# A transformer block on eight cores: resident weights later in the queue, the first MLP-up rows by token halves, halo sums and first casts moved

### What is the reference?

```python
def rmsnorm(x, g):
    inv = lax.rsqrt(jnp.mean(x * x, axis=-1, keepdims=True) + EPS)
    return x * inv * g

# x (4, 2048, 4096) float32, D_FF = 16384, CONV_WIDTH = GMLP_WIDTH = 2048
h = x
xn = rmsnorm(h, mix_norm_g)
proj = jnp.einsum('bsd,de->bse', xn, w_in)               # 10240 columns
b_gate, c_gate, h_in, u, v = jnp.split(proj, split_points, axis=-1)
y_a = short_conv_mixer(b_gate, c_gate, h_in, conv_w)     # causal, 3 taps: needs 2 tokens of halo
y_b = chunked_spatial_gating(gelu(u), gelu(v), spatial_w, spatial_b)
y = concatenate([rmsnorm(y_a, conv_out_norm_g), rmsnorm(y_b, gmlp_out_norm_g)])
h = h + jnp.einsum('bse,ed->bsd', y, w_out)
xn = rmsnorm(h, mlp_norm_g)
a = jnp.square(jax.nn.relu(jnp.einsum('bsd,df->bsf', xn, w_up)))
h = h + jnp.einsum('bsf,fd->bsd', a, w_down)
return rmsnorm(h, final_norm_g)
```

### What does the change do?

The number of warm-up products on TensorE goes from 20 to 44, and a first ScalarE activation stands beside them. The chunks 4 and 5 of x move from GpSimd's queue to SyncE's, behind the first weights, and GpSimd's first load waits until these weights have landed (`B_fb`) where it waited for chunk 2 of x. The squares of chunks 0 to 3 move from VectorE to ScalarE, behind the casts of the first weights. The halo's scaling and squares come after the token half of the second piece, its sum after that of the fourth. The first two rows of MLP up run as first half of both, then second half of both. The load of `wlx` stands after the fifth weight tile of the last full block. In the tail the mean square over seven of the eight column blocks is formed ahead of the last, and the last scalings go in single blocks of columns.

```diff
-NWARM = 20
+NWARM = 44
...
@@ -421,8 +421,13 @@
                 writes=[B_fa[k]])
         P.dma("sp", s_misc["wb"], lambda e: e.dma_start(out=fst[0], in_=order[0][:, 2048:4096]),
               writes=[B_fb])
+        xload(4)
+        xload(5)
+        P.wait("pool", B_fb.w)
         P.dma("act", s_misc["xh"], lambda e: e.dma_start(out=xhs, in_=xh), writes=[B_xhs])
         P.dve(lambda e: e.memset(ones_f[:], 1.0), writes=[B_const])
+        P.act(lambda e: e.activation(out=stat[:, 63:64], in_=ones_f[:, 0:1], func=AF.Square),
+              reads=[B_const], writes=[Buf("pre")])
         warm = ones_f[:].bitcast(BF16)
         P.pe([lambda e: e.matmul(pst[7][:, 0:256], lhsT=warm[:, 0:128], rhs=warm, start=True, stop=True)
               for _ in range(NWARM)], reads=[B_const], writes=[B_ps[7]])
...
-        later = ["x4", "x5", "v1", "x6", "x7", "u1"]
+        later = ["v1", "x6", "x7", "u1"]
...
@@ -454,35 +459,32 @@
             a, b = xst[k % 8]
             P.act(lambda e: e.activation(out=XT[:, k, 2:2 + TOK], in_=a, func=AF.Copy, scale=g1[:, k:k + 1]),
                   reads=[b, B_pcol], writes=[B_XT[k]])
-            s_, bs = sqx[k % 8]
-            if k == 0:
-                P.dve(lambda e: e.tensor_tensor(out=sqacc, in0=a, in1=a, op=ALU.mult), reads=[b], writes=B_sqa)
-            else:
-                if k < 4:
-                    P.dve(lambda e: e.tensor_tensor(out=s_, in0=a, in1=a, op=ALU.mult), reads=[b], writes=[bs])
-                else:
-                    P.act(lambda e: e.activation(out=s_, in_=a, func=AF.Square), reads=[b], writes=[bs])
-                P.dve(lambda e: e.tensor_tensor(out=sqacc, in0=sqacc, in1=s_, op=ALU.add),
-                      reads=[bs] + B_sqa, writes=B_sqa)
             if k < 4:
                 P.dve(lambda e: e.tensor_copy(out=slots[0][:, k * 512:(k + 1) * 512],
                                               in_=fst[1][:, k * 512:(k + 1) * 512]),
                       reads=[B_fa[k]], writes=[B_s0[k]])
-            if k == 2:
-                P.wait("pool", b.w)
+            s_, bs = sqx[k % 8]
+            if k == 0:
+                P.act(lambda e: e.activation(out=sqacc, in_=a, func=AF.Square), reads=[b], writes=B_sqa)
+            else:
+                P.act(lambda e: e.activation(out=s_, in_=a, func=AF.Square), reads=[b], writes=[bs])
+                P.dve(lambda e: e.tensor_tensor(out=sqacc, in0=sqacc, in1=s_, op=ALU.add),
+                      reads=[bs] + B_sqa, writes=B_sqa)
             if k >= 4:
                 pump(k + 8)
 
         def misc_loads():
             P.dma("pool", s_misc["spw"], lambda e: e.dma_start(out=WmT, in_=sp_w), writes=[B_wm])
 
-        def halo():
+        def halo_dve():
             P.dve(lambda e: e.tensor_tensor(
                 out=XT[:, :, 0:2], in0=xhs.rearrange("p (c h) -> p c h", h=2),
                 in1=g1.unsqueeze(2).to_broadcast([128, 32, 2]), op=ALU.mult),
                 reads=[B_xhs, B_pcol], writes=B_XTh)
             P.dve(lambda e: e.tensor_tensor(out=sqh, in0=xhs, in1=xhs, op=ALU.mult),
                   reads=[B_xhs], writes=[B_sqh])
+
+        def halo_sum():
             bnk, bb = bank()
             mm(bnk, 0, 64, [(ones_f[:], sqh)], [B_sqh, B_const], bb)
             P.dve(lambda e: e.reduce_sum(out=inv_bc[:, 0:2],
...
@@ -523,8 +525,10 @@
                        [B_XT[k0 + k], B_s0[k] if q == 0 else B_s1[0] if q == 1 else bsl], bb, k == 0, k == n - 1)
                     if k == n - 1:
                         gather(bnk, bb, t, q)
-            if q == 2:
-                halo()
+            if q == 1:
+                halo_dve()
+            if q == 3:
+                halo_sum()
             if q == 3:
                 misc_loads()
             if q == 4:
...
@@ -799,25 +803,36 @@
                 out=a[:, 0:n, :], in_=a_d[c0:c0 + n].rearrange("c p t -> p c t")),
                 reads=B_ad[c0:c0 + n], writes=[b])
 
-        for f in range(DFF // 128):
-            sl, bsl = take()
+        def up_piece(f, p, sl, bsl):
             at, bat = aT[f % 3]
+            s = slice(p * 512, (p + 1) * 512)
+            bnk, bb = bank()
+            cuts = [0, 28, 32] if f < 2 else [0, 32]
+            for k0, k1 in zip(cuts, cuts[1:]):
+                mm(bnk, 0, 512, [(sl[:, kc * 128:(kc + 1) * 128], X2[:, kc, s]) for kc in range(k0, k1)],
+                   [bsl] + [B_X2[kc][t] for kc in range(k0, k1) for t in range(p * 4, p * 4 + 4)],
+                   bb, k0 == 0, k1 == KC)
+            r_, br = rr[p]
+            P.act(lambda e: e.activation(out=r_, in_=bnk[:], func=AF.Relu), reads=[bb], writes=[br])
+            P.act(lambda e: e.activation(out=at[:, s], in_=r_, func=AF.Square), reads=[br], writes=[bat])
+
+        def up_store(f):
+            at, bat = aT[f % 3]
+            P.dma("sp", s_aT[f % 3], lambda e: e.dma_start(out=a_d[f], in_=at), reads=[bat], writes=[B_ad[f]])
+
+
+        w0, w1 = take(), take()
+        for p in range(2):
+            up_piece(0, p, *w0)
+            up_piece(1, p, *w1)
+        up_store(0)
+        up_store(1)
+        for f in range(2, DFF // 128):
+            w = take()
             for p in range(2):
-                s = slice(p * 512, (p + 1) * 512)
-                bnk, bb = bank()
-                cuts = [0, 28, 32] if f == 0 else [0, 32]
-                for k0, k1 in zip(cuts, cuts[1:]):
-                    mm(bnk, 0, 512, [(sl[:, kc * 128:(kc + 1) * 128], X2[:, kc, s]) for kc in range(k0, k1)],
-                       [bsl] + [B_X2[kc][t] for kc in range(k0, k1) for t in range(p * 4, p * 4 + 4)],
-                       bb, k0 == 0, k1 == KC)
-                r_, br = rr[p]
-                P.act(lambda e, bnk=bnk, r_=r_: e.activation(out=r_, in_=bnk[:], func=AF.Relu),
-                      reads=[bb], writes=[br])
-                P.act(lambda e, r_=r_, s=s, at=at: e.activation(out=at[:, s], in_=r_, func=AF.Square),
-                      reads=[br], writes=[bat])
-            P.dma("sp", s_aT[f % 3], lambda e, f=f, at=at: e.dma_start(out=a_d[f], in_=at),
-                  reads=[bat], writes=[B_ad[f]])
-            if f == 2:
+                up_piece(f, p, *w)
+            up_store(f)
+            if f == 4:
                 for b in range(4):
                     acc_load(b)
             if f == 16:
...
@@ -848,7 +863,7 @@
                     mm(bnk, 0, 512, [(a[:, fc, t * 128:(t + 1) * 128], sl[:, fc * 512:(fc + 1) * 512])
                                      for fc in range(n)], [bsl, ba], bb)
                     down_tile(bnk, bb, t, b)
-                if f == nb - 1 and b == 0:
+                if f == nb - 1 and b == 4:
                     for i in range(2):
                         P.dma("pool", s_wlx[i], lambda e, i=i: e.dma_start(
                             out=wlx[:, i * 4096:(i + 1) * 4096], in_=w_lst[4 + i]), writes=[B_wlx[i]])
...
@@ -930,7 +945,16 @@
             bnk, bb = bank()
             mm(bnk, 0, 512, [(al[:, fc, t * 128:(t + 1) * 128], lw(b, fc)[0]) for fc in range(LASTF)],
                [lw(b, fc)[1] for fc in range(LASTF)] + [B_al], bb)
+            seen_sum = B_statp.w
             down_tile(bnk, bb, t, b, last=True)
+            if (t, b) == (NT - 1, 7):
+
+                P.wait("dve", seen_sum)
+                P.dve(lambda e: e.reduce_sum(out=tmp8[:, 0:1], in_=statp[:, t * 8:t * 8 + 7], axis=AXX),
+                      writes=[B_st["tmp8"]])
+                P.dve(lambda e: e.tensor_scalar(out=tmp8[:, 0:1], in0=tmp8[:, 0:1], scalar1=1.0 / D,
+                                                scalar2=EPS, op0=ALU.mult, op1=ALU.add),
+                      reads=[B_st["tmp8"]], writes=[B_st["tmp8"]])
             if b in (1, 3):
                 gain(t, b - 1, b + 1, "pool")
             if b == (4 if t < 3 else 7) and t < NT - 1:
@@ -939,13 +963,16 @@
             tick()
         flush()
         t = NT - 1
-        norm1(t)
+        P.act(lambda e: e.activation(out=fin8[:, t:t + 1], in_=statp[:, t * 8 + 7:t * 8 + 8], func=AF.Sqrt,
+                                     scale=1.0 / D, bias=tmp8[:, 0:1]),
+              reads=[B_statp, B_st["tmp8"]], writes=[B_fin[t]])
         norm2(t)
-        for i in range(2):
-            scale(t, i * 2, i * 2 + 2, "act")
-            both(t, 4 + i * 2, 6 + i * 2)
-            store(t, i, i * 2, i * 2 + 2)
-            store(t, 2 + i, 4 + i * 2, 6 + i * 2)
+        for b in range(4):
+            scale(t, b, b + 1, "act")
+            both(t, 4 + b, 5 + b)
+            if b in (1, 3):
+                store(t, b // 2, b - 1, b + 1)
+                store(t, 2 + b // 2, 3 + b, 5 + b)
         for t in range(NT):
             for hh in range(4):
                 if s_o[t][hh].val:
```

More of the change, by code:

```diff
@@ L308, in build_nc @@
         fin8 = stat[:, 40:48]
-        s_x = [newsem("s_x%d" % i) for i in range(4)]
+        s_x = [newsem("s_x%d" % i) for i in range(6)]
         s_xp = [newsem("s_xp%d" % i) for i in range(8)]
```

### What did one profiled run look like?

The page is one execution under the profiler, slowest core; times in us unless marked ns, Lnnn a source line. Parts: engine busy times, 40 slices in busy tenths (PEclk is TensorE's granted clock), DMA queues, the critical chain, the costliest instruction groups (busy, mean ns, idle before and its releaser), DMA issues.

```text
span 5160.6 us, 60962 instructions; the slowest of 8 cores (5148.3 to 5160.6 us)
## 1 busy us (share of the span) xinstructions
PE 5118.2 (99%) x24778; PEld 2416.5 (47%) x24778; DVE 1309.7 (25%) x1779; ACT 603.5 (12%) x1014; POOL 260.2 (5%) x424
## 2 busy tenths in 40 slices
PE   8999999999999999999999999999999999999999
PEld 3445555554444444444444444444444444444444
DVE  7223222223331000000000000034444444444446
ACT  4212000000111111111111111100000000000004
POOL 1000000000000000000000000000000000000003
PEclk9999999999999999999999999999999999999999
DMA  9444444447997554444444444465444445445545
GB/s 225 80 81 78 74 74 77 79 81 168 178 168 172 120 127 100 92 96 99 92 96 98 92 96 98 92 149 109 90 95 93 90 98 104 89 87 104 108 81 180
DMA packets 152497, 556.10 MB, mean 108 GB/s; under 512 B 45088, under 2 KB 47136, under 8 KB 108448
## 3 DMA queue, kind: packets, MB, share of 16 engines
q0 software_dynamic: 58032, 400.06, 42.6%
q1 hardware_dynamic: 93904, 152.07, 10.3%
q10 hardware_dynamic: 288, 0.09, 0.0%
HBM read 862.02 MB, written 67.11 MB: 180 GB/s over the span
## 4 chain that ended last, share of the span: by engine, by line
PE 97%; DMA 2%; DVE 0%; issue 0%; SPq 0%; ACT 0%; DVEq 0%; POOL 0%; POOLq 0%; ACTq 0%
PE ps L390 97%; DMA ws<-w_out 1%; DMA ws<-w_dn 0%; DMA ws<-w_kq 0%; DMA AB<-TT 0%; DVE AB L502 0%; DVE TT L559 0%; PE ps L659 0%; SPq L419 0%; SPq L409 0%; DVE TT L768 0%; DVE TT L599 0%; DVE AB L575 0%; DVE AB L914 0%; ACT TT L602 0%
## 5 line engine op out<-in xcount | busy, mean ns | idle before, releaser
L390 PE MATMUL ps<-AB,ws 128*128 128x512 bf16 (+1 forms) x13312 | 2665.8, 363 | 7.0 <-DMA AB<-TT 3.9
L390 PEld LDWEIGHTS ps<-AB,ws 128*128 128x128 bf16 x13312 | 1297.0, 98 | 1368.2 <-issue 16.2
L390 PE MATMUL ps<-ws,TT 128*128 128x512 bf16 x8064 | 1745.2, 379 | 10.1 <-DMA ws<-w_dn 10.1
L831 DVE SCALAR_TENSOR_TENSOR AB<-ps,stat,AB 128x512 f32<-128x512 f32 x1088 | 814.3, 750 | 2714.3 <-PE ps L390 2714.2
L390 PEld LDWEIGHTS ps<-ws,TT 128*128 128x128 bf16 x8064 | 789.7, 98 | 963.8 <-issue 14.2
L390 PE MATMUL ps<-ws,AB 128*128 128x512 bf16 x3072 | 667.8, 380 | 8.1 <-ACT AB L455 3.7
L390 PEld LDWEIGHTS ps<-ws,AB 128*128 128x128 bf16 x3072 | 300.3, 98 | 373.5 <-issue 14.5
L814 ACT ACTIVATE TT<-ps 128x512 f32<-128x512 f32 x256 | 152.9, 597 | 1424.0 <-PE ps L390 1424.0
L836 ACT ACTIVATE TT<-AB 128x512 bf16<-128x512 f32 x64 | 40.3, 630 | 1719.7 <-DVE AB L831 1715.8
L768 DVE SCALAR_TENSOR_TENSOR TT<-ps,stat,TT 128x512 f32<-128x512 f32 x128 | 95.7, 751 | 290.8 <-PE ps L390 275.5
L816 ACT ACTIVATE TT<-TT 128x512 bf16<-128x512 f32 x256 | 161.2, 629 | 35.6 <-DMA a_d<-TT 4.2
(11 more groups left out here) (77 smaller groups left out, 619.8 us busy)
## 6 DMA issues: line engine op xcount, KB each, us to landing
ws<-w_up POOLq DMA_DIRECT2D x128, 1024.0 KB, 8.3
ws<-w_dn POOLq DMA_DIRECT2D x80, 1024.0 KB, 8.0
ws<-w_cv POOLq DMA_DIRECT2D x48, 1024.0 KB, 9.0
ws<-w_dn POOLq DMA_DIRECT2D x48, 896.0 KB, 7.6
ws<-w_out POOLq DMA_DIRECT2D x32, 1024.0 KB, 15.6
a_d<-TT SPq DMA_DIRECT2D x128, 256.0 KB, 7.7
TT<-a_d SPq DMA_DIRECT2D x10, 2048.0 KB, 14.8
ws<-w_kq POOLq DMA_DIRECT2D x18, 1024.0 KB, 9.3
```

Source lines behind the costliest of these rows:

```text
L390: fns.append(lambda e, l=l, r=r, i=i: e.matmul(bnk[:, lo:lo + n], lhsT=l, rhs=r, start=first and i == 0, stop=last and i == len(pairs) - 1))
L831: P.dve(lambda e: e.scalar_tensor_tensor(out=acc[:, b, t, :], in0=bnk[:], scalar=inv2m[:, t:t + 1], in1=acc[:, b, t, :], op0=ALU.mult, op1 ...
```

### How fast was the old version?

| | before |
|---|---|
| time, median of 3 runs | 5163.21 us |
| lowest and highest | 5162.14 and 6021.61 us |
| the profiled execution's own time | 5162.19 us |
| its span, slowest core (core 7) | 5160.6 us |
| spans of the eight cores | 5148.3 to 5160.6 us |
| TensorE busy | 5118.2 us (99%), 24,778 products |
| VectorE, ScalarE, GpSimd busy | 1309.7, 603.5, 260.2 us |
| mean granted TensorE clock, core 7 | 0.997 |

### What was expected?

The tensor engine was taken to bound the kernel, busy 99% of the span. Terms of 12 + 5.5 + 3.9 + 3 + 0.3 = 24.7 us off 5163.2 gave 5139 us, 5131 to 5150 with 8 chances in 10.

### What happened to the run time?

Change in run time: -0.46%.

The changed kernel took 5139.34 us, median of four runs, against 5163.44 us: 24.1 us less. The ratio is 0.9954, with a 95% interval of 0.9934 to 0.9973. That is 5138.8 us for the changed kernel, so 24.4 us less in this measure. The kernel before ran in three sets with 5163.2, 5163.8 and 5164.8 us, so a difference under about 2 us between sets shows nothing.

What follows compares the result with a forecast made beforehand.

Steps and rivals of the forecast that it cites:

- TensorE bounds the kernel: Whole kernel: the tensor engine is busy 99% of the span, so the change can only win back waits and slow products behind them.
- MLP down, 12 us: Last full block: 10.1 us wait on weights queued behind GpSimd's 35.73 us hold, plus about 2 us of slow products.
- MLP up, 5.5 us: Start of MLP up: 3.9 us wait for the last transposes, then 13 products 1.8 us too long; together 5.5 us.
- Halo, 3.9 us: Halo sums: 3.9 us because VectorE reaches them only behind its evictions; moved, that goes.
- First casts, held-back loads and squares, 3 us: Start: first weight casts end their wait at 22.20 us; holding GpSimd's loads and moving squares off VectorE wins an estimated 3 us.
- Tail, 0.3 us: End of the kernel: the tail wins about 0.3 us.
- The way it could have ended slower: Held-back loads starve the second and third input groups by some 20 us, resident loads stall last tiles 15 us: about 5173 us.

### Why was the prediction right, and which of its terms were off?

The main cause of the measured 24.1 us is three waits of TensorE that went, most of them with slow products behind them. By stages (medians of eight cores) MLP down gave 12.9 us, MLP up 5.4 us and the halo 6.2 to 6.7 us; the rest of the reworked start gave nothing and cost about 1.5 us of its stage. The forecast was 5139 us from terms of 12, 5.5, 3.9, 3 and 0.3 us. That its total fits so closely is in part luck: the halo was sized too small, and the first casts were counted at 3 us and gave none.

**TensorE bounds the kernel, so only its waits and the slow products behind them can go: right.** The stages without such a wait kept their time: 1446.9 and 1447.0 us between the input sums and the end of the out projection, 74.2 us twice in the last block.

**MLP down, 12 us: right in size, half right in mechanism.** The stage went from 1703.3 to 1690.4 us, and with the resident loads back in their old place the kernel took 5152.72 us in one run. The prediction blamed the hold: GpSimd sat for 35.73 us on loads whose buffer was in use, and later weights waited behind them. With a sixteenth of these loads left in the old place, GpSimd sat for the same 35.73 us, the three late tiles went out at the same point, TensorE waited 0.50 us, and the stage took at most 1.2 us more. The first late tile landed after 10.12 us there, nearly in time, and after 19.74 us in the kernel before, where 2 MB of resident weights were issued ahead of it. So the hold used up the lead, and the traffic put ahead of the late tiles made the stall. The size was read a little short: the prediction added 2 us for nine slow products, where its view ended, but from 4978.3 to 4984.0 us 14 products took 5.65 us at a granted clock of 0.50, the lower of the two levels. On that core the stage gave 13.0 us, so some 2.9 us lay behind the wait of 10.12. The Trainium skill, "DMA: Bandwidth & Descriptors", section "Two DMAs through the same engine are not ordered", says that within one queue of one DMA engine descriptors start in order but are pipelined; these two landing times agree with it.

**MLP up, 5.5 us: right.** The prediction counted the wait on the last transposes and the slow products behind it. The stage went from 1773.5 to 1768.1 us. With the two rows again in sequence, and the later loads of the sums kept, a wait of 4.70 us on the transposes came back on the slowest core, and the stage took 1772.1 us in the median and up to 1774.3 us. That shows 4.0 of the 5.4 us for the order of the halves; for the rest the cause stays open.

**Halo, 3.9 us: too small.** The prediction counted the wait alone. With the halo back in one piece the start took 146.0 us against 139.3, 6.7 us, and the kernel 7.4 us more; with the halo moved and nothing else of the start changed, the start fell from 144.0 to 137.8 us, 6.2 us. Most of the missing part is what the prediction had counted for the two other waits: slow products behind the gap. In the kernel before, 64 products after this wait took 15.66 us, and the next 64 took 13.98; the granted clock of that stretch was 0.89: 0.65 from 65.1 to 70 us, then 1.00. Of the two levels, 1.2 and 2.4 GHz, TensorE runs part of it at the lower one after the wait. The Trainium skill, "TensorE: Matmul & The Clock Gate", Part 1, says that the clock is gated by how busy the engine has recently been, and the trace agrees: the clock was 1.00 over the same products once the wait had gone.

**First casts, held-back loads and squares, 3 us: wrong, about 0 or less.** The prediction gave this as an estimate, with no working, from the casts of the first weights that ended a wait at 22.20 us. With all of this undone and the halo still moved, the kernel took 5139.0 us against 5138.8, and the start 137.8 us against 139.3. The step that failed took one earlier transfer for a shorter stage, and left out what the held-back loads cost. The gain was small: 22.20 us was the slowest core's, and over the eight cores the median start of these casts went from 21.3 to 20.7 us, that of the first piece's second half from 23.5 to 22.9. The price was an empty stretch. GpSimd's first load went out at 20.1 to 22.0 us and not at 12.2 to 13.1, and once the first weights had landed the DMA engines had little left to move: on the slowest core their busy share from 22 to 24 us was 0.07, and 0.97 before the change. By 70 us the cores had 15.9 to 17.3 MB, where they had 17.6 to 18.1. The third piece began at 45.4 us, against 45.1 before, and four cores then waited 0.3 to 1.9 us for its weights. The Trainium skill, "DMA: Bandwidth & Descriptors", section "Issuing engines are not separate DMA queues", says that transfers issued by several engines run on the same DMA engines and interleave. The trace agrees as far as it goes: before the change the DMA engines' busy share was about 1.00 from 10 to 65 us, so there a load could come earlier only ahead of another. That the empty stretch is the whole price is not shown: with the hold alone shortened again it went (share 1.00 to 1.04), but the first weights came later and the start took 140.6 us.

**Tail, 0.3 us: not seen.** From the last 16 products to the end of the span it was 15.5 us before and 15.8 after, with cores from 15.2 to 17.4 us; the difference is inside that spread. In five later profiles with the same tail the median was 15.3 to 15.4 us, so 0.1 to 0.3 us may be there; that is not shown.

**The way it could have ended slower**, by the prediction, was that held-back loads starve the next input groups by 20 us and the resident loads stall the last tiles by 15. The first did show, as waits of 1.9 us on the slowest core; the second did not: TensorE ran through the last full block to its end without a gap.

What stays open: undone one at a time, resident loads, halo and row order cost 13.9, 7.4 and 8.1 us, 29.4 in all, while the change won 24.4 in the same measure. The metric is the slowest of eight cores, and in the run with the rows in sequence 2 us lay in the out projection, which that edit does not touch. On its longest core, the stretch from the column sums to the end of the out projection took 1448.7 to 1455.3 us in seven profiles; why it varies so was not tried.

### What carries over to other kernels?

When a load blocks a queue, price the hold and the bytes apart: how much lead do the loads behind it lose, and how much traffic is put ahead of them? Here the hold with little traffic cost at most 1.2 us, the traffic without a hold, four tiles later, nothing, and both together 13. Price a wait of TensorE with the slow products behind it. And when loads are held back so that one transfer lands earlier, look at the DMA engines' busy share right behind that landing: here 0.6 us of earlier weights were paid for with a stretch in which almost nothing moved.

### What was not expected of the hardware?

Two transfers of 1 MB ahead in the same queue, where two of 64 KB had stood, made the tile behind them land 9.6 us later (19.74 against 10.12 us). That is about 2.0 MB in 9.6 us, an estimate of some 200 GB/s as written.

What a wait of TensorE costs on top, in slow products behind it, did not grow with its length. Behind the halo it was 1.7 us after a wait of 3.9 (64 products in 15.66 us against 13.98) and 2.3 us after one of 5.51 (16.23 against 13.97). By the excess of a core's stage over the same stage without a wait, an estimate from the cores of two profiles, MLP up lost 0.1 to 2.7 us on top of waits of 2.0 to 4.7 us, and MLP down 1.9 to 3.1 us on top of waits of 6.7 to 11.0 us. A fixed 2 us per wait comes nearer here than a share of the wait, and single waits of up to 3.7 us cost almost nothing on top.
